# Transposing the attention probabilities of layer one by VectorE in 32x32 squares and a DRAM scratch in place of TensorE

## The chip, the cores and the metric

One core of one Trainium2 chip runs the whole program. The metric is the device time of one execution in microseconds (us), shown as the median of three runs. The core has a matrix engine (TensorE, PE in the profile), a vector engine (VectorE, DVE), an activation engine (ScalarE, ACT), a general engine (GpSimd, POOL), a queue that only issues transfers (SyncE, SP), and 16 DMA engines between DRAM and the on-chip memory (SBUF). TensorE writes to PSUM.

## What is computed

Two transformer layers over one sequence of 256 tokens with 2048 channels, all in float32. Layer one has a convolution branch and an attention branch with 16 heads of 64 channels over 2 key/value heads. The attention looks at a window of 128 tokens in blocks of 128. Cut to what the change touches:

```python
scores = einsum("bnqkgd,bnskd->bnkgqs", q, kk) * scale       # per block of 128 queries
scores = where(valid, scores, NEG_INF)
m = maximum(max(scores, -1), sink)
p = exp(scores - m)
denom = sum(p, -1) + exp(sink - m)
out = einsum("bnkgqs,bnskd->bnqkgd", p / denom, vv)
y_attn = out * silu(a_gate)
y = concat([y_conv, y_attn]) @ w_out + b_out
```

The convolution branch (31 taps per channel over 1024 channels, then a layer norm over the channels) runs in the same stretch of the kernel. Layer two (sparse attention, linear attention, cross attention, feed-forward) follows and is not touched.

## The kernel before

The time is laid out in *steps*. A step multiplies two k-tiles of 128 rows of a weight matrix with the 256 tokens. Each weight is split into a high and a low float32r part, so that a product takes three matmuls (lines 385 to 387 with 512 columns, 430 to 432 with the result turned and 256 columns). Columns of weights make groups of 8 steps: cm0 and cm1 (steps 0 to 15, convolution inputs), q0, q1 (16 to 31), kv (32 to 39), cm2, cm3 (40 to 55), ag0, ag1 (56 to 71, attention gate), ga0, ga1 (72 to 87, convolution gate), then the output matrix (wo, from 88).

Every engine has its instructions in an order written by hand, by step, and waits for semaphores. What is said of a step p:

- SP loads the weights four chunks of two steps ahead (`raw`).
- ScalarE casts the high part of step p+3 first (`split_hi`, line 446), when TensorE has ended step p-1.
- VectorE then makes the low part of step p+3 (`split_lo` by `keep_up`, line 461) and does what belongs to its *turn* p, in this order: inputs of the convolution, `normalize`, `softmax`, the gate, and at the end some taps of the convolution (`conv`, lines 2041 and 2045): 3 a turn in steps 40 to 63, 4 in steps 64 to 82. The 248 taps just fill these turns. All waits are inside the turns, so what stands behind a waiting instruction waits too.
- TensorE multiplies step p and then runs the small pieces of attention and convolution that are due. At the end of step 83 (`LN`) it sums the convolution over the channels (`channel_parts`, line 991), which waits for all 248 taps (`s_conv`).

The attention runs over 8 pairs of heads; pair u has its scores at step 44 + 3u (`pair_slot`). The constants say how many steps later the rest follows:

```python
SM, EX, PT, PV, NM = 1, 2, 3, 5, 7
GATE = [G["ag1"]["s0"] + 3, G["ga0"]["s0"] + 2]
```

`scores(u)` (lines 942, 945) writes PSUM. One step later VectorE's `softmax(u)` adds the mask and finds the maxima (lines 2057 to 2063). Two steps later ScalarE's `exps(u)` leaves the probabilities in `sS` (line 1513). Three and four steps later TensorE transposes the three 128x128 blocks of each head (`probs_T`, line 955), and ScalarE copies them from PSUM to `pT` (`probs_copy`, line 1523). Five and six steps later TensorE multiplies them with the values (`pv`, lines 965 to 968), and seven steps later VectorE divides (`normalize`, lines 2069 to 2072). At steps 67 and 74 (`GATE`) VectorE multiplies with the gate, and one step later TensorE transposes the gated rows (`build_pe`, line 308).

The feed-forward part of layer two already transposes its hidden rows another way: VectorE turns 128x512 in squares of 32x32 (line 2700), GpSimd issues eight writes to a DRAM scratch `turned` (line 879), waits for all of them, and issues one read back (line 883).

Of the kernel before, what the change touches and what calls it, by code (L numbers as in the profile page):

```python
# [29 lines left out]
P = 128  # L30
# [46 lines left out]
def stack_kernel(nc, a, out):  # L77
# [83 lines left out]
    with ExitStack() as ctx:  # L161
# [320 lines left out]
        pT = put("pT", 190, [P, 2, 3 * P])  # L482
# [38 lines left out]
        s_pt = sem("probs_transposed")  # L521
        s_pTc = sem("probs_T_ready")
# [273 lines left out]
        def _(pool):  # L796
# [59 lines left out]
            window_mask()  # L856
            pool.wait_ge(s_xl, built("mem", KT))
# [35 lines left out]
        SM, EX, PT, PV, NM = 1, 2, 3, 5, 7  # L893
        GATE = [G["ag1"]["s0"] + 3, G["ga0"]["s0"] + 2]
# [10 lines left out]
        def _(pe):  # L905
# [43 lines left out]
            def probs_T(u, h):  # L949
                n = 2 * u + h  # L950
                pe.wait_ge(s_exp, u + 1)
                if n >= 1:
                    pe.wait_ge(s_pTc, n)
                for j in range(3):
                    last = pe.transpose(ps_m[2][:, j * P:(j + 1) * P], sS[:, 2 * (u % 2) + h, j * P:(j + 1) * P], ident[:])  # L955
                last.then_inc(s_pt, 1)

            def pv(u, h):
                n = 2 * u + h
                pe.wait_ge(s_pTc, n + 1)  # L960
# [4 lines left out]
                pe.matmul(ps_m[3][:, o:o + HD], pT[:, h, 0:P], v_sb[:, 0, k:k + HD], start=True, stop=True)  # L965
                o += P
                pe.matmul(ps_m[3][:, o:o + HD], pT[:, h, P:2 * P], v_sb[:, 0, k:k + HD], start=True, stop=False)
                pe.matmul(ps_m[3][:, o:o + HD], pT[:, h, 2 * P:], v_sb[:, 1, k:k + HD],
                          start=False, stop=True).then_inc(s_pv, 1)

            def attn_slot(p):
                if p in pair_slot:
                    scores(pair_slot[p])
                for h in range(2):
                    if p - PT - h in pair_slot:
                        probs_T(pair_slot[p - PT - h], h)
# [23 lines left out]
            def before_y(u):  # L1000
                if u == 0:
                    pe.wait_ge(s_yat, 1)
                    pe.wait_ge(s_sm, HEADS // 2)
                if u == 2:
                    pe.wait_ge(s_yat, 2)
                    pe.wait_ge(s_pTc, HEADS)
# [469 lines left out]
        def _(act):  # L1476
# [41 lines left out]
            def probs_copy(u, h):  # L1518
                n = 2 * u + h
                act.wait_ge(s_pt, n + 1)  # L1520
                if n >= 2:
                    act.wait_ge(s_pv, n - 1)
                act.copy(pT[:, h, :], ps_m[2][:, 0:3 * P]).then_inc(s_pTc, 1)

            def attn_slot(p):
                for h in range(2):
                    if p - PT - 1 - h in pair_slot:
# [1230 lines left out]
```

## Time and profile before

| | |
|---|---|
| median of three runs | 1616.67 us (1613.57 to 1616.75) |
| span of the profiled execution, first to last instruction | 1611.6 us |
| the profiled execution's own time | not given apart from its span; the median is 5.1 us above the span |
| TensorE busy | 1601.1 us (99%) |
| VectorE busy | 1052.7 us (65%) |
| ScalarE busy | 784.8 us (49%) |
| GpSimd busy | 93.9 us (6%) |
| granted TensorE clock | 1.000 |
| DMA | 320.52 MB, 199 GB/s in the mean |

The profile is of one execution. Its rows give a start in us from the span's beginning, a duration, the engine, the source line and the operation with the tile that is written and those that are read; in square brackets stands how long the engine was idle before, and what ended that. Matmuls are pipelined and their ends are modelled, so the distance from one start to the next says what a matmul costs the queue. The chain is followed back from the last instruction to what released it each time.

### The profile page before, as it was taken

To read this page: it belongs to the slowest core of one execution; us is meant where nothing else is said; L and a number is where in the kernel's file an instruction comes from. 1 tells how busy PE (TensorE), PEld (TensorE's weight loads), DVE (VectorE), ACT (ScalarE), POOL (GpSimd) and SP (SyncE) were. 2 spreads that over 40 slices of the span, in tenths; PEclk is the share of its full clock that TensorE was granted. 3 is DMA by queue.
4 is the path that set the end of the run, shared out by engine and by line. 5 is a ranking of instruction groups with operands and counts; after the bars stand their busy time and mean duration, and the time that the engine had idled before them with its cause. 6 is when DMAs were issued, how large, how long until landed. Compare 5 with 4: busy or idle time off the path is not lost.

```text
span 1611.6 us, 23663 instructions
## 1 busy us (share of the span) xinstructions
PE 1601.1 (99%) x8869; PEld 1361.1 (84%) x8869; DVE 1052.7 (65%) x1485; ACT 784.8 (49%) x1096; POOL 93.9 (6%) x155
## 2 busy tenths in 40 slices
PE   8999999999999999999999999999999999999999
PEld 8999889888877988788888888888888888888887
DVE  5989898878765767976666655555554555555544
ACT  4346664654544565664464644444443344444432
POOL 3000000000100000000000011111100001111100
PEclk9999999999999999999999999999999999999999
DMA  9555444858676553458654566666666556666663
GB/s 294 186 167 180 148 147 164 304 187 290 200 264 205 145 178 123 128 166 294 195 180 149 168 230 210 223 220 211 218 197 197 194 185 233 209 225 217 211 205 108
DMA packets 173403, 320.52 MB, mean 199 GB/s; under 512 B 7459, under 2 KB 43601, under 8 KB 172160
## 3 DMA queue, kind: packets, MB, share of 16 engines
q1 hardware_dynamic: 167184, 298.05, 56.5%
q0 software_dynamic: 6128, 21.23, 3.8%
q8 instruction: 61, 1.00, 0.3%
q14 instruction: 30, 0.25, 0.0%
HBM read 306.66 MB, written 12.58 MB: 198 GB/s over the span
## 4 chain that ended last, share of the span: by engine, by line
PE 98%; DMA 1%; issue 1%; POOL 0%; DVE 0%; ACT 0%; DVEq 0%; ACTq 0%; POOLq 0%
PE ps_g L385 26%; PE ps_g L387 26%; PE ps_g L386 26%; PE ps_g L430 4%; PE ps_g L431 4%; PE ps_g L432 4%; PE ps_m L308 1%; PE ps_m L1099 0%; PE ps_m L1157 0%; PE ps_m L955 0%; PE ps_m L1080 0%; POOL turned L879 0%; DMA hnT<-turned 0%; PE ps_g L405 0%; PE ps_g L404 0%
## 5 line engine op out<-in xcount | busy, mean ns | idle before, releaser
L461 DVE TENSOR_TENSOR lo<-raw,hi 128x1024 fp32r<-128x1024 f32 (+3 forms) x551 | 650.9, 1185 | 467.0 <-ACT hi L446 461.6
L446 ACT CAST hi<-raw 128x1024 fp32r<-128x1024 f32 (+3 forms) x551 | 561.7, 1021 | 725.7 <-PE ps_g L387 630.4
L385 PE MATMUL ps_g<-hi,aH 128*128 128x512 f32 (+3 forms) x1376 | 529.3, 385 | 0.0
L387 PE MATMUL ps_g<-hi,aL 128*128 128x512 f32 (+3 forms) x1376 | 519.9, 378 | 0.0
L386 PE MATMUL ps_g<-lo,aH 128*128 128x512 f32 (+3 forms) x1376 | 519.3, 377 | 0.0
L385 PEld LDWEIGHTS ps_g<-hi,aH 128*128 128x128 f32 x1376 | 258.8, 188 | 49.3 <-issue 3.6
L387 PEld LDWEIGHTS ps_g<-hi,aL 128*128 128x128 f32 x1376 | 258.6, 188 | 48.6
L386 PEld LDWEIGHTS ps_g<-lo,aH 128*128 128x128 f32 x1376 | 259.0, 188 | 45.9 <-issue 0.5
L430 PE MATMUL ps_g<-aH,hi 128*128 128x256 f32 x512 | 148.0, 289 | 1.2 <-DVE lo L455 1.2
L431 PE MATMUL ps_g<-aL,hi 128*128 128x256 f32 x512 | 145.9, 285 | 0.0
L432 PE MATMUL ps_g<-aH,lo 128*128 128x256 f32 x512 | 145.8, 285 | 0.0
L385 PE MATMUL ps_g<-hi,guH 128*128 128x512 f32 x336 | 130.8, 389 | 0.5 <-DVE guL L2706 0.5
L386 PE MATMUL ps_g<-lo,guH 128*128 128x512 f32 x336 | 130.7, 389 | 0.0
L387 PE MATMUL ps_g<-hi,guL 128*128 128x512 f32 x336 | 130.7, 389 | 0.0
L879 POOL DMA_DIRECT2D turned<-hb x88 | 64.5, 741 | 637.7 <-DVE hb L2700 637.5
L430 PEld LDWEIGHTS ps_g<-aH,hi 128*128 128x128 f32 x512 | 99.2, 194 | 2.8 <-DVE aL L337 1.6
L2045 DVE SCALAR_TENSOR_TENSOR cT<-hT,convw,cT 128x256 f32<-128x256 f32 x240 | 101.0, 478 | 0.0
L431 PEld LDWEIGHTS ps_g<-aL,hi 128*128 128x128 f32 x512 | 99.3, 194 | 0.0
L432 PEld LDWEIGHTS ps_g<-aH,lo 128*128 128x128 f32 x512 | 99.2, 194 | 0.0
L385 PEld LDWEIGHTS ps_g<-hi,guH 128*128 128x128 f32 x336 | 63.1, 188 | 13.9 <-DVE guL L2706 0.9
L387 PEld LDWEIGHTS ps_g<-hi,guL 128*128 128x128 f32 x336 | 63.1, 188 | 13.2
L386 PEld LDWEIGHTS ps_g<-lo,guH 128*128 128x128 f32 x336 | 63.1, 188 | 13.0
(418 smaller groups left out, 1340.6 us busy)
## 6 DMA issues: line engine op xcount, KB each, us to landing
raw<-in_w_gu_dram SPq DMA_DIRECT2D x88, 1024.0 KB, 5.1
raw<-in_w_in_dram SPq DMA_DIRECT2D x60, 1024.0 KB, 5.0
raw<-in_w_down_dram SPq DMA_DIRECT2D x44, 1024.0 KB, 5.1
raw<-in_w_out_dram SPq DMA_DIRECT2D x32, 1024.0 KB, 5.1
raw<-in_w_in_dram SPq DMA_DIRECT2D x42, 512.0 KB, 5.0
raw<-in_w_ck_dram SPq DMA_DIRECT2D x8, 1024.0 KB, 5.4
raw<-in_w_cv_dram SPq DMA_DIRECT2D x8, 1024.0 KB, 5.5
turned<-hb POOLq DMA_DIRECT2D x88, 64.0 KB, 4.4
```

The costliest lines, as they stand in the source:

```text
L308: last = pe.transpose(build_bank(name, u)[:, (2 * k + t) * P:(2 * k + t + 1) * P], src(2 * u + k, t), ident[:])
L385: pe.matmul(dst, xh, wh, start=first, stop=False)
L386: pe.matmul(dst, xh, wl, start=False, stop=False)
L387: last = pe.matmul(dst, xl, wh, start=False, stop=final)
L430: pe.matmul(dst, wh, aH[:, kk, :], start=first and ct % 2 == 0, stop=False)
L431: pe.matmul(dst, wh, aL[:, kk, :], start=False, stop=False)
L432: last = pe.matmul(dst, wl, aH[:, kk, :], start=False, stop=final and ct % 2 == 1)
L446: act.copy(step_view(hi, s), raw_view(s)).then_inc(s_hi, 1)
L461: dve.tensor_tensor(step_view(lo, s), raw_view(s), step_view(hi, s).bitcast(F32), ALU.subtract).then_inc(s_lo, 1)
L879: pool.dma_start(turned[:, :, :, t, q, :].rearrange("b r k c -> r k b c"), hb[32 * q:32 * q + 32, t, :].rearrange("r (k b c) -> r k b c", ...
L2045: dve.scalar_tensor_tensor(out=cT[:, ct, :], in0=src, scalar=w, in1=cT[:, ct, :], op0=ALU.mult, op1=ALU.add).then_inc(s_conv, 1)
```

## The change

The probabilities of a pair, 128 queries by 768 (two heads, three blocks of 128 keys), are transposed on VectorE in 32x32 squares by one instruction from `sS` to a new tile `sB` (`probs_blocks`, three steps after the scores). That leaves the squares in place and only turns each. GpSimd then issues four writes, one for each 32 rows, that put the squares in turned order into a DRAM scratch `turned1`, in pieces of 32 numbers (128 bytes); when all four are stored it issues one read of 128 rows of 768 numbers into `pT`. TensorE's `probs_T` and ScalarE's `probs_copy` are gone. `pT`, `sB` and `turned1` hold two pairs each. The products come 8 and 9 steps after the scores instead of 5 and 6, the division 10 instead of 7, and the second gate at step 77 instead of 74. What TensorE multiplies is otherwise the same.

```diff
--- before.py
+++ after.py
@@ -479,7 +479,9 @@
         kT = put("kT", 157.25, [P, KVH, T])
         v_sb = put("v_sb", 159.25, [P, TT, P])
         sS = put("sS", 160.25, [P, 4, 3 * P])
-        pT = put("pT", 190, [P, 2, 3 * P])
+        pT = put("pT", 190, [P, 2, 6, P])
+        sB = put("sB", 196, [P, 2, 6 * P])
+        turned1 = nc.dram_tensor("turned1", (2, 4, 32, 6, 4, 32), F32, kind="Internal").ap()
         k_dup = put("k_dup", 163.25, [P, TT, KVH, 2, HD])
         mx = put("mx", 166.25, [P, HEADS, 2])
         den = put("den", 166.375, [P, HEADS, 2])
@@ -518,8 +520,9 @@
         s_sc = sem("scores")
         s_sm = sem("scores_shifted")
         s_exp = sem("exp_done")
-        s_pt = sem("probs_transposed")
-        s_pTc = sem("probs_T_ready")
+        s_pb = sem("probs_blocks_transposed")
+        s_pw = sem("probs_blocks_stored")
+        s_pr = sem("probs_T_loaded")
         s_pv = sem("pv_done")
         s_yn = sem("pv_normalized")
         s_yat = sem("attn_gated")
@@ -854,6 +857,19 @@
             pool.dma_start(bgate[:], a["b_nsa_gate_2"][0].partition_broadcast(P)).then_inc(s_par, 16)
             pool.memset(hT[:, :, 0:TAPS - 1], 0.0).then_inc(s_pad, 1)
             window_mask()
+            for u in range(HEADS // 2):
+                pool.wait_ge(s_pb, u + 1)
+                if u >= 2:
+                    pool.wait_ge(s_pr, 16 * (u - 1))
+                for q in range(4):
+                    pool.dma_start(turned1[u % 2, :, :, :, q, :].rearrange("b r x c -> r x b c"),
+                                   sB[32 * q:32 * q + 32, u % 2].rearrange("r (x b c) -> r x b c", x=6, b=4)
+                                   ).then_inc(s_pw, 16)
+                pool.wait_ge(s_pw, 16 * 4 * (u + 1))
+                if u >= 2:
+                    pool.wait_ge(s_pv, 2 * u - 2)
+                pool.dma_start(pT[:, u % 2].rearrange("p x t -> p (x t)"),
+                               turned1[u % 2].rearrange("b r x q c -> (b r) (x q c)")).then_inc(s_pr, 16)
             pool.wait_ge(s_xl, built("mem", KT))
             pool.dma_start(kept_hi, keysH[:]).then_inc(s_kept, 16)
             for h in range(2):
@@ -890,8 +906,8 @@
         after_kv = G["kv"]["s0"] + 8
         KT_AT = after_kv + 2
         pair_slot = {after_kv + 4 + 3 * u: u for u in range(HEADS // 2)}
-        SM, EX, PT, PV, NM = 1, 2, 3, 5, 7
-        GATE = [G["ag1"]["s0"] + 3, G["ga0"]["s0"] + 2]
+        SM, EX, TB, PV, NM = 1, 2, 3, 8, 10
+        GATE = [G["ag1"]["s0"] + 3, G["ga0"]["s0"] + 5]
         LN = G["ga1"]["s0"] + 3
         first_wo = G["wo0first"]["s0"]
         nsa_units = {3 + 2 * u if u < 7 else 10 + u: u for u in range(2 * QH)}
@@ -946,34 +962,22 @@
                                      start=True, stop=True)
                 last.then_inc(s_sc, 1)
 
-            def probs_T(u, h):
-                n = 2 * u + h
-                pe.wait_ge(s_exp, u + 1)
-                if n >= 1:
-                    pe.wait_ge(s_pTc, n)
-                for j in range(3):
-                    last = pe.transpose(ps_m[2][:, j * P:(j + 1) * P], sS[:, 2 * (u % 2) + h, j * P:(j + 1) * P], ident[:])
-                last.then_inc(s_pt, 1)
-
             def pv(u, h):
-                n = 2 * u + h
-                pe.wait_ge(s_pTc, n + 1)
+                pe.wait_ge(s_pr, 16 * (u + 1))
                 if u >= 1:
                     pe.wait_ge(s_yn, u)
                 k = u // (HEADS // KVH // 2) * HD
                 o = (u % 2) * T + h * HD
-                pe.matmul(ps_m[3][:, o:o + HD], pT[:, h, 0:P], v_sb[:, 0, k:k + HD], start=True, stop=True)
+                p0, p1, p2 = [pT[:, u % 2, 3 * h + j, :] for j in range(3)]
+                pe.matmul(ps_m[3][:, o:o + HD], p0, v_sb[:, 0, k:k + HD], start=True, stop=True)
                 o += P
-                pe.matmul(ps_m[3][:, o:o + HD], pT[:, h, P:2 * P], v_sb[:, 0, k:k + HD], start=True, stop=False)
-                pe.matmul(ps_m[3][:, o:o + HD], pT[:, h, 2 * P:], v_sb[:, 1, k:k + HD],
+                pe.matmul(ps_m[3][:, o:o + HD], p1, v_sb[:, 0, k:k + HD], start=True, stop=False)
+                pe.matmul(ps_m[3][:, o:o + HD], p2, v_sb[:, 1, k:k + HD],
                           start=False, stop=True).then_inc(s_pv, 1)
 
             def attn_slot(p):
                 if p in pair_slot:
                     scores(pair_slot[p])
-                for h in range(2):
-                    if p - PT - h in pair_slot:
-                        probs_T(pair_slot[p - PT - h], h)
                 for h in range(2):
                     if p - PV - h in pair_slot:
                         pv(pair_slot[p - PV - h], h)
@@ -1003,7 +1007,6 @@
                     pe.wait_ge(s_sm, HEADS // 2)
                 if u == 2:
                     pe.wait_ge(s_yat, 2)
-                    pe.wait_ge(s_pTc, HEADS)
 
             for g in groups[:11]:
                 for j in range(g["ns"]):
@@ -1515,17 +1518,7 @@
                     last = act.activation(esk[:, n, :], mx[:, n, :], ACT.Exp, bias=sinks[:, n:n + 1])
                 last.then_inc(s_exp, 1)
 
-            def probs_copy(u, h):
-                n = 2 * u + h
-                act.wait_ge(s_pt, n + 1)
-                if n >= 2:
-                    act.wait_ge(s_pv, n - 1)
-                act.copy(pT[:, h, :], ps_m[2][:, 0:3 * P]).then_inc(s_pTc, 1)
-
             def attn_slot(p):
-                for h in range(2):
-                    if p - PT - 1 - h in pair_slot:
-                        probs_copy(pair_slot[p - PT - 1 - h], h)
                 if p - EX in pair_slot:
                     exps(pair_slot[p - EX])
 
@@ -2052,7 +2045,7 @@
                     link(dve.tensor_scalar(nsk[:], sinks[:], -1.0, None, ALU.mult))
                 dve.wait_ge(s_sc, u + 1)
                 if u >= 2:
-                    dve.wait_ge(s_pt, 2 * u - 2)
+                    dve.wait_ge(s_pb, u - 1)
                 for h in range(2):
                     last = dve.scalar_tensor_tensor(out=sS[:, b + h, :], in0=ps_m[h][:, 0:3 * P], scalar=HD ** -0.5,
                                                     in1=mask1[:], op0=ALU.mult, op1=ALU.add)
@@ -2062,6 +2055,13 @@
                 link(dve.tensor_reduce(two[:, :, 1], sS[:, b:b + 2, P:], AX_X, ALU.max, negate=True))
                 dve.tensor_tensor(two, two, nsk[:, 2 * u:2 * u + 2].unsqueeze(2).to_broadcast([P, 2, TT]),
                                   ALU.min).then_inc(s_sm, 1)
+
+            def probs_blocks(u):
+                b = 2 * (u % 2)
+                dve.wait_ge(s_exp, u + 1)
+                if u >= 2:
+                    dve.wait_ge(s_pw, 16 * 4 * (u - 1))
+                dve.transpose(sB[:, u % 2], sS[:, b:b + 2, :].rearrange("p h c -> p (h c)")).then_inc(s_pb, 1)
 
             def normalize(u):
                 two = slice(2 * u, 2 * u + 2)
@@ -2142,6 +2142,8 @@
                     normalize(pair_slot[p - NM])
                 if p - SM in pair_slot:
                     softmax(pair_slot[p - SM])
+                if p - TB in pair_slot:
+                    probs_blocks(pair_slot[p - TB])
                 for h in range(2):
                     if p == G[f"ag{h}"]["s0"] + 8:
                         evac_gate(h)
```

On TensorE, the pieces behind the matmuls of step 53 (scores of pair 3). Before, with the transposes of pair 2 (L955) and the second product of pair 1 (L965 to L968):

```order
L942 MATMUL ps_m<-kT,qT 128x128 x2
L945 MATMUL ps_m<-kT,qT 128x256 x2
L955 MATMUL ps_m<-ident,sS 128x128 x3
L965 MATMUL ps_m<-v_sb,pT 128x64
L967 MATMUL ps_m<-v_sb,pT 128x64
L968 MATMUL ps_m<-v_sb,pT 128x64
```

Changed (lines of the changed kernel), where the product is that of pair 0:

```order
L958 MATMUL ps_m<-kT,qT 128x128 x2
L961 MATMUL ps_m<-kT,qT 128x256 x2
L972 MATMUL ps_m<-v_sb,pT 128x64
L974 MATMUL ps_m<-v_sb,pT 128x64
L975 MATMUL ps_m<-v_sb,pT 128x64
```

The transposes are gone from here, and those of a step without scores too; the products belong to the pair before.

On VectorE, from the maxima of one pair to the next division. Before:

```order
L2063 TENSOR_TENSOR mx<-mx,nsk 128x4
L2045 SCALAR_TENSOR_TENSOR cT<-hT,convw,cT 128x256 x3
L461 TENSOR_TENSOR lo<-raw,hi 128x1024
L2045 SCALAR_TENSOR_TENSOR cT<-hT,convw,cT 128x256 x3
L461 TENSOR_TENSOR lo<-raw,hi 128x1024
L2045 SCALAR_TENSOR_TENSOR cT<-hT,convw,cT 128x256 x3
L461 TENSOR_TENSOR lo<-raw,hi 128x1024
L2069 TENSOR_TENSOR den<-den,esk 128x4
```

Changed, at the same place (there the first division comes one pair later):

```order
L2056 TENSOR_TENSOR mx<-mx,nsk 128x4
L2038 SCALAR_TENSOR_TENSOR cT<-hT,convw,cT 128x256 x3
L461 TENSOR_TENSOR lo<-raw,hi 128x1024
L2038 SCALAR_TENSOR_TENSOR cT<-hT,convw,cT 128x256 x3
L461 TENSOR_TENSOR lo<-raw,hi 128x1024
L2064 STREAM_TRANSPOSE sB<-sS 128x768
L2038 SCALAR_TENSOR_TENSOR cT<-hT,convw,cT 128x256 x3
L461 TENSOR_TENSOR lo<-raw,hi 128x1024
L2069 TENSOR_TENSOR den<-den,esk 128x4
```

The new transpose stands ahead of the taps of its turn and of the next low part.

On GpSimd, whose queue had nothing between its masks and the stores of the memory's operand, the rows between these two now are, eight times:

```order
L865 DMA turned<-sB 192x4x32 x4
L871 DMA pT<-turned 128x768
```

`turned` in these rows is `turned1`.

## Rows read from the trace of the kernel before

**Rows 1.** The page: the span, and the chain that ended last by engine.

```profile
span 1611.6 us, 23663 instructions
PE 98%; DMA 1%; issue 1%; POOL 0%; DVE 0%; ACT 0%; DVEq 0%; ACTq 0%; POOLq 0%
```

**Rows 2.** Busy time by stretch: length, PE, PEld, DVE, ACT, POOL, clock, DMA share, GB/s.

```profile
143.50:201.50 58.00, 58.00 (x413) 51.57 (x412) 52.60 (x106) 37.83 (x85) 0.00 (x0) 1.00 0.45 147
201.50:269.00 67.50, 67.50 (x471) 62.05 (x469) 67.09 (x133) 36.42 (x58) 0.00 (x0) 1.00 0.47 151
```

**Rows 3.** The chain in order of time (start, us, what): transposes, and scores.

```profile
143.56 0.48 PE ps_m L955 x3
146.91 0.33 PE ps_m L955 x3
...
188.04 0.42 PE ps_m L942 x4
...
199.32 0.42 PE ps_m L942 x4
```

**Rows 4.** Order of time on TensorE at step 83's end (start, us, engine, line).

```profile
268.67 0.28 PE L431 MATMUL ps_g<-aL,hi 128*128 128x256 f32 x1
268.79 0.28 PE L432 MATMUL ps_g<-aH,lo 128*128 128x256 f32 x1
269.00 1.07 PE L991 MATMUL ps_m<-cT,ones 128*32 128x256 f32 x16
```

**Rows 5.** Order of time on VectorE: turn 82, its split and last taps.

```profile
266.01 1.22 DVE L461 TENSOR_TENSOR lo<-raw,hi 128x1024 fp32r<-128x1024 f32 x1
267.15 1.67 DVE L2045 SCALAR_TENSOR_TENSOR cT<-hT,convw,cT 128x256 f32<-128x256 f32 x4
```

**Rows 6.** Order of time on VectorE: every row with idle time, 143.5 to 269.

```profile
152.95 1.22 DVE L461 TENSOR_TENSOR lo<-raw,hi 128x1024 fp32r<-128x1024 f32 x1 [0.43 <-ACT hi L446]
...
163.15 1.23 DVE L461 TENSOR_TENSOR lo<-raw,hi 128x1024 fp32r<-128x1024 f32 x1 [0.22 <-ACT hi L446]
...
166.44 1.22 DVE L461 TENSOR_TENSOR lo<-raw,hi 128x1024 fp32r<-128x1024 f32 x1 [0.87 <-ACT hi L446]
...
174.77 1.23 DVE L461 TENSOR_TENSOR lo<-raw,hi 128x1024 fp32r<-128x1024 f32 x1 [0.68 <-ACT hi L446]
176.99 0.88 DVE L2020 SCALAR_TENSOR_TENSOR hT<-ps_g,cols,stg 128x256 f32<-128x256 f32 x2 [0.99 <-ACT stg L1492]
...
187.56 1.22 DVE L461 TENSOR_TENSOR lo<-raw,hi 128x1024 fp32r<-128x1024 f32 x1 [0.94 <-ACT hi L446]
...
200.49 1.23 DVE L461 TENSOR_TENSOR lo<-raw,hi 128x1024 fp32r<-128x1024 f32 x1 [0.64 <-ACT hi L446]
```

**Rows 7.** Order of time on VectorE in the feed-forward part: two transposes, the next.

```profile
934.55 1.31 DVE L2700 STREAM_TRANSPOSE hb<-hn 128x512 f32<-128x512 f32 x2
...
935.78 2.38 DVE L461 TENSOR_TENSOR lo<-raw,hi 128x1024 fp32r<-128x1024 f32 x2
```

**Rows 8.** GpSimd there in order of time; landing of the writes, the read.

```profile
936.15 5.91 POOL L879 DMA_DIRECT2D turned<-hb  x8 [189.64 <-DVE hb L2700]
...
947.34 0.56 POOL L883 DMA_DIRECT2D hnT<-turned  x1 [5.28 <-DMA turned<-hb]
...
DMA to landing us min/median/max: 2.3/4.5/5.7
...
DMA to landing us min/median/max: 5.8/5.8/5.8
```

**Rows 9.** Order of time on TensorE at the kernel's start.

```profile
8.44 0.55 PE L430 MATMUL ps_g<-aH,hi 128*128 128x256 f32 x1 [1.24 <-DVE lo L455]
...
13.27 0.41 PE L431 MATMUL ps_g<-aL,hi 128*128 128x256 f32 x1
13.48 0.36 PE L432 MATMUL ps_g<-aH,lo 128*128 128x256 f32 x1
```

**Rows 10.** Order of time on ScalarE ahead of the sigmoid of cm3.

```profile
174.75 1.28 ACT L1492 ACT_TABLE_LOAD   x1
```

## The prediction

> **What bounds the kernel now.** I read the page first: the span is 1611.6 us, and the chain that ended last runs over TensorE for 98% of it [rows 1]. So anything taken off TensorE shortens the kernel, unless another engine then makes TensorE wait. The second view, the busy time by stretch, says which engine that would be here (TensorE itself is busy throughout, at a granted clock of 1.00). Between 143.5 and 201.5 us (steps 48 to 62) VectorE is busy 52.60 of 58.00 us, and between 201.5 and 269 us (to the end of step 83) 67.09 of 67.50 [rows 2]. The stage that is changed is thus the one where VectorE has the least left.
>
> The third view, the order of time around 269 us, shows where the two meet. TensorE's last matmul of step 83 starts at 268.79, and after it the sums over channels (L991) start at 269.00 [rows 4]; these wait for all 248 convolution taps. VectorE's last group of taps starts at 267.15 and ends 1.67 us later, at 268.82 [rows 5]. A matmul of this shape takes 0.12 us of the queue (268.67 to 268.79 is the spacing [rows 4]), so TensorE reaches the sums at 268.91: VectorE is ready 0.09 us earlier. There is no slack here. The time of the whole kernel is set at this point by whichever of the two comes last, and after it TensorE goes on densely in either case.
>
> **The change part by part.**
>
> Removed from TensorE: 48 transposes, in 16 groups of three. On the chain a group behind the scores counts 0.48 us and one alone 0.33 us [rows 3]. There are 8 of each: 8 x 0.81 = 6.5 us. Without any wait TensorE would reach the end of step 83 at 268.91 - 6.5 = 262.4.
>
> Removed from ScalarE: 16 copies of 128x384. ScalarE is not on the chain, and I count nothing for them, except that its exponentials may start sooner behind VectorE's maxima, which is part of the idle time below.
>
> Added to VectorE: 8 transposes of 128x768 in squares. The nearest rows are the transposes in the feed-forward part: two of 128x512 start at 934.55, and the next instruction starts at 935.78 [rows 7], so 1.23 / 2 = 0.615 us each. The split L461 takes 266.01 to 267.15, 1.14 us, for 1024 columns [rows 5]. If both have the same pace, 512 columns are 1.14 - 0.615 = 0.525 us and 0.09 is fixed. For 768 columns that gives 0.79 + 0.09 = 0.88 us, and 8 x 0.88 = 7.0 us. Taken wholly in proportion (0.615 x 1.5 = 0.92) it would be 7.4. They stand ahead of the taps of their step in VectorE's queue, so every later split and tap waits behind them.
>
> What of these 7.0 us finds idle time: from the first transpose to the end of the taps VectorE has seven idle gaps, 0.43, 0.22, 0.87, 0.68, 0.99, 0.94 and 0.64 us, together 4.77 [rows 6]; after 200.49 there is none. Six of them (3.78) end with ScalarE's cast of the next weights, which itself waits for TensorE or stands behind the exponentials. When VectorE is late and TensorE early, these vanish. The seventh, 0.99, ends with the sigmoid behind a table load of 1.28 us [rows 10], which comes after the cast that VectorE has also just used; it moves along with it, and I let only 0.2 of it vanish. So VectorE ends the taps 7.0 - 4.0 = 3.0 us later, at about 271.9.
>
> TensorE, there at 262.4 if nothing held it, therefore loses all of the 6.5 us in waits, and 3.0 us more: 9.5 us in all, spread over the places where it needs VectorE (the weights' low parts, the gated rows of step 68 and 78, the normalized pair before each product) and ending at the sums of step 83. Behind the sums everything follows in the old order and spacing, and TensorE has no later wait that could swallow 3 us. **Sum: +3.0 us**, with 0.1 for the semaphore from the last tap to the sums: +3.1. Bounds: all 4.77 us of idle time taken and nothing else, +2.3; none of it taken, +7.0.
>
> Added to GpSimd and the DMA queues: per pair four writes with 768 pieces of 128 bytes and one read. In the feed-forward part eight writes of 512 such pieces occupy GpSimd from 936.15 for 5.91 us, land up to 5.7 us after issue, and the read is issued at 947.34, which is 11.2 us after the first; it lands 5.8 us later [rows 8]. An issue of 512 pieces takes 5.91 / 8 = 0.74 us and the read's, of 128 rows, 0.56; at that slope 768 pieces take 0.86, and four issues some 3.5 us. With 5 us to land and 0.56 for the read, GpSimd is taken for some 9 us a pair. Pairs are 11.28 us apart (188.04 to 199.32 [rows 3]), or 10.5 without the transposes. From transpose to loaded operand it is 3.5 + 5 + 5.6 = 14 us. The products moved from step 5 to step 8 behind the scores, which is five steps after VectorE's turn: 5/3 x 10.5 = 17.5 us, less what VectorE lags. So it fits, with little over, and I count nothing for it. The bounds are 0 and the first rival's price. Weights are not held up: the DMA engines are busy 0.45 and 0.47 of these stretches [rows 2], and the same kind of traffic runs in the feed-forward part with TensorE on the chain.
>
> SP's wait for the last product (ahead of the rows of the layer norm) falls 3 steps later, at step 74, but stands behind loads that are issued past step 88: nothing. The second gate and its transposes move from steps 74 to 77 and 75 to 78; they are needed at step 90, and cost TensorE the same 8 transposes there: nothing.
>
> Weighed against a rule: a square-wise transpose here costs 0.88 / 6 = 0.15 us for 128x128, and TensorE's cost 0.11 to 0.16 on the chain [rows 3], so the work is not made cheaper; it is moved to the engine that has none to spare. The Trainium skill (VectorE: DVE Perf Modes, Rules for kernel authors) advises TensorE for a 128x128 transpose if its result may be in PSUM, which speaks against this change. Its table of transpose paths gives 311 ns for VectorE in bf16; by that estimate 48 of them would be 14.9 us and the sum +11, but the rows of this trace have half of it.
>
> **The rivals.**
>
> *GpSimd's round becomes the bound (slower still).* If a pair occupies GpSimd as long as a round of the feed-forward part, 11.2 + 0.56 = 11.8 us [rows 8], it is longer than the 10.5 us of three steps, and the pairs queue. The first transpose ends near 144.5 (TensorE's first stood at 143.56 [rows 3]); the eighth read is then issued at 144.6 + 11.2 + 7 x 11.8 = 238.4 and lands at 244; with two products and one step (4.1 us), and the cast and so on, VectorE's turn 75 starts at 249. From there to the end of the taps are eight turns of a split and four taps, 2.8 us each (266.01 to 268.82 [rows 5]), and the gate, the low parts of the gated rows and the normalizing, 2048 columns and some small instructions, 3 us by L461's pace: 274, or +5. Each us more per round adds 7. It decides from 11.5 us. For it: pieces of 128 bytes, and each write 1.5 times as large. Against: only four issues in place of eight, and three quarters of the pieces.
>
> *TensorE's clock falls during the waits.* At the start of the kernel the matmuls that follow its first waits stand 0.21 us apart for 256 columns (the 1.2 GHz level), from 8.44 to 13.48 [rows 9], where 0.12 is the rule later (the 2.4 GHz level [rows 4]). 24 matmuls at 0.09 more are 2.2 us. If 9.5 us of waits bring this once or twice in this stage, it is +5 to +7.5. Against: the waits come in pieces of 1 to 2 us. The Trainium skill (TensorE: Matmul & The Clock Gate, Why this matters for your kernels) warns of idle gaps between bursts of matmuls in just this sense; no gap inside the kernel before shows it.
>
> *The saving comes through (faster).* If the transposes cost VectorE so little that its taps end no later than TensorE needs them, up to 6.5 us come off: 1610.2. The point where it turns is a price of (4.0 - 3.2) / 8 = 0.1 us per transpose for a gain of over 0.2%, and 0.5 for no loss. Rows 7 have 0.6 for a smaller one. It would need the taps not to be what VectorE ends with.
>
> *It evens out.* If more idle time vanishes than I let, or the wait at step 83 is shorter, it is 0 to +2.
>
> **How the numbers follow.** The span of the profiled execution is 1611.6 us [rows 1], and the median of the three runs 1616.67, 5.1 more, which I take as what lies around the span and leave as it is: 1616.67 + 3.1 = 1619.8. About 0.2% (3.2 us) is what a measurement of this kernel can tell from no change, and my sum stands right at it. Chances: VectorE bound, +2.3 to +4.5: 0.62, half of it over 3.2. GpSimd's round, +5 and more: 0.15. The clock: 0.08. Evens out: 0.10. Saving comes through: 0.05. So slower 0.31 + 0.15 + 0.08 = 0.54, same 0.31 + 0.10 = 0.41, faster 0.05. The range of 8 in 10 leaves out the saving, half of what evens out, and GpSimd's round beyond +8: 1617.2 to 1625.
>
> **What would show it.** Right: VectorE without a gap from about 150 us to the last tap, which ends near 272; TensorE with new waits between step 52 and 83, some 9 us in all, named as waits on VectorE (L461's low parts, the gate, the normalizing, the taps), and the sums at 272; transposes of 0.88 to the next start. Wrong: sums before 268 (then a term of VectorE is too large), TensorE waiting for the load of pT in most pairs (then GpSimd's round is the bound), or matmuls 0.2 us apart for 256 columns after a wait.

## The result, and the profile after

| | before | after |
|---|---|---|
| median of 21 runs each | 1614.62 us | 1617.59 us |
| lowest and highest | 1613.11 to 1617.45 us | 1614.87 to 1619.11 us |
| span of the profiled execution | 1611.6 us | 1616.7 us |

The ratio after to before is 1.0015, with a 95% interval of 1.0009 to 1.0021: 1.5 to 3.4 us slower. TensorE is relieved, and the kernel is a little slower. The shift is real, and its middle lies below the 0.2% at which the prediction drew its line; the upper end of the interval is just above it. The first median of before, 1616.67, was of three runs only.

The page of the changed kernel, its span and its chain by engine, answers to [rows 1]:

```profile
span 1616.7 us, 23588 instructions
PE 90%; DVE 7%; issue 1%; ACT 1%; DMA 1%; POOL 0%; DVEq 0%; ACTq 0%; POOLq 0%
```

The chain ran over TensorE for 98% before. Now 7% of it (some 113 us) are VectorE's: it has gone over to the other engine for the stretch of the change. The busy times by stretch (columns as in [rows 2]) say the same:

```profile
143.50:201.50 58.00, 57.84 (x386) 50.24 (x385) 56.59 (x111) 33.77 (x75) 22.28 (x28) 1.00 0.67 214
201.50:269.00 67.50, 63.95 (x441) 58.77 (x440) 67.05 (x131) 33.36 (x52) 9.80 (x13) 0.97 0.56 183
```

VectorE has gone from 52.60 to 56.59 of 58.00 us in the first stretch and is full in the second; TensorE, full before, now stands idle for 3.7 us of the two. VectorE in order of time (start, us, what; idle time in brackets): the first turning and what follows it, the one gap of more than 0.2 us that is left up to the last tap, and the last taps.

```profile
143.44 0.97 DVE L2064 STREAM_TRANSPOSE sB<-sS 128x768 f32<-128x768 f32 x1
144.34 1.24 DVE L2038 SCALAR_TENSOR_TENSOR cT<-hT,convw,cT 128x256 f32<-128x256 f32 x3
145.49 1.22 DVE L461 TENSOR_TENSOR lo<-raw,hi 128x1024 fp32r<-128x1024 f32 x1
...
175.74 0.88 DVE L2013 SCALAR_TENSOR_TENSOR hT<-ps_g,cols,stg 128x256 f32<-128x256 f32 x2 [0.82 <-ACT stg L1495]
...
269.17 1.67 DVE L2038 SCALAR_TENSOR_TENSOR cT<-hT,convw,cT 128x256 f32<-128x256 f32 x4
```

A turning costs 144.34 - 143.44 = 0.90 us of the queue. Of the seven gaps of [rows 6] only the one behind the sigmoid is left, 0.82 long. The last taps end at 269.17 + 1.67 = 270.84, where they ended at 268.82 [rows 5]. TensorE waits for them there. Its row at the sums of step 83, and its waits from 143 to 285 us (total, times, longest):

```profile
270.98 1.07 PE L995 MATMUL ps_m<-cT,ones 128*32 128x256 f32 x16 [0.92 <-DVE cT L2038]
```

```profile
PE ps_m L972 <- DVE q_sb L2072: 2.0, 2, 1.9
PE ps_m L308 <- issue: 1.7, 1, 1.7
PE ps_m L995 <- DVE cT L2038: 0.9, 1, 0.9
```

The sums start 1.98 us later than at 269.00 [rows 4]: TensorE has 48 transposes less to do and is later. It waits in three kinds of places: for the normalized pair before a product, for the gated rows (L308, where the profile shows no releaser; the wait ends at 220.89, and VectorE's multiplication with the gate ends at 220.79), and for the taps. All three are VectorE's. For the low parts of the weights, which the prediction also named, it does not wait.

GpSimd in order of time for the first pair, then how long the writes (first line) and the reads (second) took to land, which answers to [rows 8]:

```profile
145.07 3.49 POOL L865 DMA_DIRECT2D turned<-sB  x4 [129.49 <-DVE sB L2064]
153.19 0.58 POOL L871 DMA_DIRECT2D pT<-turned  x1 [4.63 <-DMA turned<-sB]
155.36 3.44 POOL L865 DMA_DIRECT2D turned<-sB  x4 [1.59 <-DVE sB L2064]
...
DMA to landing us min/median/max: 2.5/4.0/6.4
...
DMA to landing us min/median/max: 3.1/3.7/5.9
```

This round is 153.19 + 0.58 - 145.07 = 8.7 us; the eight take 6.0 to 9.8. Between rounds GpSimd waits for VectorE's next turning, except once, ahead of the third, where it is itself just free; no wait of VectorE for GpSimd shows.

### The profile page after: what moved, and what is told of

It is laid out like the page before. It is cut to its first block, busy times and chain, and to the rows that moved or that the text cites. A ratio compares the mean times of both kernels' runs of the same rounds, so it can differ in the third digit from the quotient of the medians.

```text
span 1616.7 us, 23588 instructions
## 1 busy us (share of the span) xinstructions
PE 1601.8 (99%) x8821; PEld 1359.8 (84%) x8821; DVE 1058.4 (65%) x1493; ACT 778.1 (48%) x1080; POOL 127.1 (8%) x195
## 4 chain that ended last, share of the span: by engine, by line
PE 90%; DVE 7%; issue 1%; ACT 1%; DMA 1%; POOL 0%; DVEq 0%; ACTq 0%; POOLq 0%
PE ps_g L385 25%; PE ps_g L387 25%; PE ps_g L386 25%; PE ps_g L430 3%; PE ps_g L431 3%; PE ps_g L432 3%; DVE cT L2038 2%; DVE lo L461 2%; PE ps_m L308 1%; PE ps_m L1102 0%; DVE sB L2064 0%; DVE sS L2050 0%; PE ps_m L1160 0%; PE ps_m L1083 0%; POOL turned L895 0%
```

## The experiments

The theory: VectorE's queue up to the last tap sets when TensorE can go on at step 83, so that what TensorE saves is lost in waits and VectorE's added time, less what idle time it takes up, is the loss. The rivals: the way over GpSimd and the scratch (or the later values) is the cost; the cost is the half clock after waits; TensorE's saving would be worth its full size by itself. Each kernel is compared with the kernel before on the same chip; beside the ratio stands the start of the sums of step 83, 269.00 before and 270.98 after. Up to the split ahead of the first turning's place all kernels do the same, and yet this split starts between 141.67 and 142.94 in their profiled executions (142.61 before, 142.30 after). A shift at the sums is therefore counted from this split, whose start stands in brackets: the change is 2.3 us later, where the starts as they are differ by 1.98.

**The turning made short.** `dve.transpose(sB[:, u % 2, 0:32], sS[:, b, 0:32])` in place of the 768 columns.

> The changed kernel with VectorE turning only the first 32 of the 768 columns of a pair (the rest of what is stored and read back is zeros, so most of layer one's attention output is left out); the stores, the read and every wait stay. If VectorE's queue up to the last convolution tap sets the end of step 83, it gets 8 x (0.88 minus an estimated 0.15 to 0.25) = 5 to 6 us back: the last tap ends 3 to 4 us before that of the kernel before, and the time is 3 to 4 us under the kernel before (ratio 0.9975 to 0.998). If GpSimd's round of stores and read sets it, nothing is won: 2 us above, as the change itself. If the granted clock in the waits of TensorE sets it, it stays above the kernel before too.

Ratio 0.9978 (0.9969 to 0.9987), 3.5 us under the kernel before. TensorE at the sums:

```profile
265.81 1.07 PE L996 MATMUL ps_m<-cT,ones 128*32 128x256 f32 x16 [0.92 <-DVE cT L2039]
```

Everything else of the change is still there, the four writes, the read, the products three steps later, and the loss of 2.3 us has become a gain of 3.4 us at the sums (split at 142.87). So VectorE's turning is the price. Even now TensorE waits for the taps (0.92), so not all that it saves comes through: the theory's own bound. The rival GpSimd falls.

**The values later.**

```diff
-        SM, EX, TB, PV, NM = 1, 2, 3, 8, 10
-        GATE = [G["ag1"]["s0"] + 3, G["ga0"]["s0"] + 5]
+        SM, EX, TB, PV, NM = 1, 2, 3, 9, 11
+        GATE = [G["ag1"]["s0"] + 3, G["ga0"]["s0"] + 6]
```

> The changed kernel with the values multiplied 9 instead of 8 steps after the scores, the normalization 11 instead of 10, and the second gate one step later. If VectorE's queue sets the end, the waits of TensorE only move: 1.5 to 2.6 us above the kernel before, as the change itself (2.0 between its runs' groups). If it is the waits on the values' way (the two of 1.9 and 1.7 us at 214.91 and 220.89 in the changed kernel's trace), up to 3.6 us come back: 1.6 us under the kernel before to 0.

Ratio 1.0015 (1.0006 to 1.0024), as the change itself.

```profile
270.06 1.07 PE L995 MATMUL ps_m<-cT,ones 128*32 128x256 f32 x16 [0.45 <-DVE cT L2038]
```

Still the taps end last, 1.5 us later at the sums than before (split at 142.14). The 0.8 us against the change is VectorE's gap behind the sigmoid, which is closed here. TensorE waits for the normalized pair as in the change, here 3.6 us in two waits where it was 2.0. The waits for the values are where TensorE loses time, but not why.

**TensorE's transposes left out, nothing in their place.** The calls of `probs_T` are gone; ScalarE's copies and VectorE's softmax wait for the exponentials instead.

> The kernel before with TensorE's 48 transposes of the probabilities left out and nothing put in their place (ScalarE still copies the same tiles, which hold other data, so layer one's attention output is wrong). If VectorE bounds the stretch, the 6.5 us of TensorE's time come through only as far as VectorE has idle time to give up (4.0 us of the seven gaps): 3 to 4.2 us under the kernel before. If TensorE's saving were worth its full size, 6.5 us. If VectorE's idle time cannot be taken up at all, 0 to 1 us.

Ratio 0.9988 (0.9979 to 0.9997), 1.9 us under the kernel before.

```profile
266.30 1.07 PE L988 MATMUL ps_m<-cT,ones 128*32 128x256 f32 x16 [0.49 <-DVE cT L2042]
```

2.8 us earlier at the sums (split at 142.73), with a wait for the taps; I had expected 3 to 4.2 in the time. What TensorE had to give shows in its order of time, where VectorE does not hold it yet: the scores of three pairs, first of this kernel, then of the kernel before.

```profile
175.03 0.49 PE L942 MATMUL ps_m<-kT,qT 64*128 64x128 f32 x4
...
185.67 0.49 PE L942 MATMUL ps_m<-kT,qT 64*128 64x128 f32 x4
...
196.32 0.49 PE L942 MATMUL ps_m<-kT,qT 64*128 64x128 f32 x4
```

```profile
176.69 0.49 PE L942 MATMUL ps_m<-kT,qT 64*128 64x128 f32 x4
...
187.97 0.49 PE L942 MATMUL ps_m<-kT,qT 64*128 64x128 f32 x4
...
199.25 0.49 PE L942 MATMUL ps_m<-kT,qT 64*128 64x128 f32 x4
```

The pairs are 10.64 us apart here and 11.28 before: 0.64 us a pair, 8 x 0.64 = 5.1 us, and not the 6.5 of the prediction. Of these 5.1, 2.8 come through, because VectorE does not end its taps sooner. The rival of the full saving falls.

**Both turnings.** The kernel before, with VectorE's eight turnings added and read by nobody.

> The kernel before, TensorE's transposes and their order kept, with VectorE's eight turnings of 128 x 768 added at the place where the change has them; their output is read by nobody. If VectorE's queue sets the end, the removal on TensorE is worth nothing and this is as slow as the change or a little slower: 2 to 3.1 us above the kernel before. If the change's loss comes from the way over GpSimd and the scratch or from the later values, this is at 0 to 1 us; if both engines' work adds up, 7 us.

Ratio 1.0025 (1.0016 to 1.0034), 4.0 us. The sums, and TensorE's only wait in the stretch:

```profile
271.69 1.07 PE L994 MATMUL ps_m<-cT,ones 128*32 128x256 f32 x16
```

```profile
PE ps_m L308 <- issue: 1.9, 1, 1.9
```

3.6 us later at the sums (split at 141.67), without GpSimd, scratch or later values. So the change's loss is there with TensorE's work kept: the removal bought some 1.3 us at the sums. VectorE's last tap ends at 270.59, 2.7 later than before counted from the split. TensorE came last here, 1.1 us behind it, after the one wait of 1.9 us, which ends at 246.16, and a stretch at the lower clock behind that wait (granted 0.86 from 244 to 248 and 0.71 from 248 to 252, by which I estimate 1.7 us lost; 1.9 + 1.7 is the whole shift). So in this kernel, unlike in the change, the clock does cost about 1 us at the sums.

**Taps on GpSimd.** If VectorE is the bound, relief of it should turn the change into a gain. The last channel tile's first 12 (or 16) taps go to GpSimd, as `tensor_scalar` and `tensor_tensor` pairs behind its four writes; VectorE's remaining taps are reordered.

> The changed kernel with the first 12 taps of the last channel tile (256 columns each) given to GpSimd, which does them while its stores land (pairs 3 to 7), each as a product and a sum; VectorE goes on from the 13th, its 236 taps in another order. If VectorE's queue sets the end, 12 x 0.33 to 0.48 = 4.0 to 5.8 us of it are gone and the stretch ends 2.0 to 3.8 us before that of the kernel before (the short turning reached 3.2): ratio 0.998 to 0.999. If GpSimd's sums come late, or hold VectorE up, or make its stores late, the time is 2 us or more above the kernel before.

> The same with 16 taps on GpSimd. If VectorE's queue sets the end, 5.3 to 7.7 us of it are gone: 3 to 5.5 us under the kernel before, with TensorE's own work (6.5 us less than before) as the floor. If GpSimd becomes the bound, it is slower than the kernel with 12.

> The kernel before, with TensorE's transposes, and the same 12 taps on GpSimd. TensorE is busy through the whole stretch there, so if both engines bound it alike, relief of VectorE alone is worth 0 to 1 us. If VectorE alone set the end of the kernel before, it is 4 us faster.

With 12: 1.0038 (1.0024 to 1.0051), sums at 274.05. With 16: 1.0085 (1.0071 to 1.0098). Counted from the split the sums are 4.7 and 12.2 us later than before (142.94 and 142.11). Both miss: slower, the second rival of the first text. VectorE does less and takes longer: its taps and splits in the changed kernel, then with 12 taps on GpSimd (count, busy us and mean ns),

```profile
L2038 DVE SCALAR_TENSOR_TENSOR cT<-hT,convw,cT 128x256 f32<-128x256 f32 x123 | 51.2, 474 | 0.0
L461 DVE TENSOR_TENSOR lo<-raw,hi 128x1024 fp32r<-128x1024 f32 x37 | 45.0, 1217 | 1.3 <-ACT hi L446 1.3
...
L2066 DVE SCALAR_TENSOR_TENSOR cT<-hT,convw,cT 128x256 f32<-128x256 f32 x112 | 50.0, 501 | 0.0
L461 DVE TENSOR_TENSOR lo<-raw,hi 128x1024 fp32r<-128x1024 f32 x37 | 47.2, 1275 | 1.4 <-ACT hi L446 1.3
```

Its order of time beside GpSimd's, in the kernel with 12:

```profile
183.63 1.62 DVE L2066 SCALAR_TENSOR_TENSOR cT<-hT,convw,cT 128x256 f32<-128x256 f32 x2
185.17 1.21 DVE L461 TENSOR_TENSOR lo<-raw,hi 128x1024 fp32r<-128x1024 f32 x1
186.31 1.74 DVE L2066 SCALAR_TENSOR_TENSOR cT<-hT,convw,cT 128x256 f32<-128x256 f32 x3
...
236.10 1.76 DVE L461 TENSOR_TENSOR lo<-raw,hi 128x1024 fp32r<-128x1024 f32 x1
```

```profile
183.62 0.74 POOL L876 TENSOR_TENSOR cT<-cT,tapped 128x256 f32<-128x256 f32 x1
184.45 0.98 POOL L874 TENSOR_SCALAR tapped<-hT,convw 128x256 f32<-128x256 f32 x1
185.51 1.47 POOL L876 TENSOR_TENSOR cT<-cT,tapped 128x256 f32<-128x256 f32 x1
```

Two taps took 1.62 us and three 1.74, where three take 1.24 (at 144.34 above); the split at 236.10 took 1.76. The one at 185.17 took its usual 1.21, and there GpSimd's sum beside it took 1.47 instead of 0.74: the delay can fall on either. A tap on GpSimd took some 2 us, and held VectorE up by more than it took off it. That is not all of the loss: TensorE also waits for the load of `pT`, 2.0 us in two waits with 12 taps and 5.7 us in one with 16, so GpSimd's stores came late too, and with 12 taps TensorE, not VectorE, came last at the sums. How the loss divides between the two was not tested.

The third kernel has the same 12 taps on GpSimd in the kernel before: ratio 1.0 (0.9991 to 1.0009), sums at 268.79, 0.4 us later counted from the split (141.96). VectorE's last taps there are

```profile
265.83 1.67 DVE L2072 SCALAR_TENSOR_TENSOR cT<-hT,convw,cT 128x256 f32<-128x256 f32 x4
```

and end at 267.50, 1.3 us ahead of the sums and only 0.7 sooner than before. So the expected relief of 4 us did not come about, and the kernel does not show what it would be worth. It shows that TensorE, which waits nowhere in this stretch, is a bound of its own: VectorE was done 1.3 us ahead and the sums were no sooner. With the transposes left out (2.8 us sooner) and with both turnings (3.6 us later) either engine's part in step 83 is shown.

**A split of the six blocks.** VectorE turns two blocks of each pair, TensorE four, with one copy of 512 columns by ScalarE (`BE` is 4):

```diff
+                for j in range(BE):
+                    last = pe.transpose(ps_m[2][:, j * P:(j + 1) * P], pair[:, j * P:(j + 1) * P], ident[:])
...
-                dve.transpose(sB[:, u % 2], sS[:, b:b + 2, :].rearrange("p h c -> p (h c)")).then_inc(s_pb, 1)
+                dve.transpose(sB[:, u % 2], sS[:, b:b + 2, :].rearrange("p h c -> p (h c)")[:, BE * P:]).then_inc(s_pb, 1)
```

> VectorE turns two of the six blocks of a pair, TensorE the other four as in the kernel before (one copy of 512 columns by ScalarE); stores and read carry the two alone. TensorE is rid of 2/6 of 6.5 = 2.2 us; a turning of 256 columns is put between 0.20 us (32 columns, measured) and 0.97 (768): 0.44, so VectorE gets about 2 us more than with the short turning, which ended 3.2 us before the kernel before: the stretch ends 1.2 us before it, and the time is 0.5 to 1.5 us under the kernel before (ratio 0.999 to 0.9997). If only TensorE counted, 2.2 us under it; if the way over GpSimd and the scratch or the later values cost something of their own, above it.

```profile
267.87 1.07 PE L1011 MATMUL ps_m<-cT,ones 128*32 128x256 f32 x16 [0.88 <-DVE cT L2063]
```

0.9 us earlier at the sums (split at 142.42), where 1.2 was expected: the theory predicts sizes between the ends, not only signs. In the time it is 0.9997 (0.9988 to 1.0006), which can't be told from no change. It is the best version found that leaves nothing out.

**The scaling on ScalarE.** VectorE keeps the reciprocals, ScalarE scales the products in four pieces; once in the change, once with three blocks on each engine, and then, for three and for two blocks, with the scaling a step later and the values, the division and the second gate a step later as well:

```diff
+                    if p - NM in pair_slot:
+                        scale_values(pair_slot[p - NM])
                     attn_slot(p)
```

> The changed kernel with the scaling of the values' output (8 x 0.42 us on VectorE) done by ScalarE in four pieces of 64 columns a pair. If VectorE's queue sets the end, about 8 x 0.34 = 2.7 us of it go: the stretch ends 0.7 us before that of the kernel before, the time is 0 to 1.5 us under it (ratio 0.999 to 1.0) and 2 to 3 us under the change. If TensorE's waits for the scaled values set it, they grow, as ScalarE comes behind VectorE: the time stays 2 us above the kernel before or more.

> Three blocks on each engine, and the scaling of the values' output on ScalarE. VectorE: 3.2 us before the kernel before with the short turning, plus 8 x about 0.37 = 3.0 us, less 2.7 for the scaling: 2.9 us before it; TensorE: 3.25 us less work. If the later of the two sets the end, the time is 2.0 to 3.2 us under the kernel before (ratio 0.998 to 0.9988). If ScalarE, which does the copies and the scaling, becomes late, it is at the kernel before or above.

> Three blocks on each engine, the scaling of the values' output on ScalarE, but a step after VectorE's reciprocals and behind the exponentials, so that ScalarE's queue does not stand before VectorE's; values, normalization and second gate one step later than in the change. VectorE: 3.2 us before the kernel before with the short turning, plus 8 x 0.37 = 3.0 us, less 2.7: 2.9 us before it; TensorE has 3.25 us less work. If the later of the two sets the end and the kernel of three blocks with the scaling in line was held up by ScalarE's 26 us of waits alone: the sums 2.3 to 3.1 us before those of the kernel before, and the time 1.5 to 3.1 us under it. If something else held it up, at the kernel before or above.

> The same with two blocks on VectorE and four on TensorE. VectorE: 1.1 us before the kernel before with two blocks (measured), and 2.7 less: 3.8 before it; TensorE has 2.2 us less work and so sets the end: the sums 2.0 to 2.2 us before those of the kernel before, the time 1 to 2.2 us under it. If VectorE's queue alone set the end, 3.8 us.

All four miss: 1.0020 (1.0011 to 1.0029), 1.0011 (1.0002 to 1.0020), 1.0050 (1.0037 to 1.0064) and 1.0034 (1.0022 to 1.0047). ScalarE does its instructions in the order written, and a wait ahead of the cast holds up the high parts of the weights, for which VectorE then waits. ScalarE's longest waits and VectorE's, from 140 to 285 us, in the first kernel (VectorE has 8.1 us in three such waits in the change):

```profile
ACT q_sb L1531 <- DVE rden L2082: 33.2, 8, 5.2
```

```profile
DVE lo L461 <- ACT hi L446: 12.2, 9, 3.6
```

and ScalarE's in the third:

```profile
ACT pT L1543 <- PE ps_m L990: 27.0, 6, 6.8
```

Moved a step on, the scaling hardly waits any more (1.1 us), but the copy to `pT` does: for the products (L990) of two pairs before, which must free its place and now come a step later. VectorE has less to do in all four than in the change, and yet they are 1.6 to 7.0 us later at the sums than the kernel before. That says nothing against VectorE's queue as the bound of the change; a third engine has come into the loop. Whether an order of ScalarE exists that gives the gain was not found.

## Why the prediction was right and wrong

Two steps of the prediction failed, both in size; the mechanism was right. The sum for VectorE's queue came to +3.1, because its term for idle time counted the lengths of the gaps alone; the sums start 2.3 us later. And the base to which the sum was added, 1616.67, took 5.1 us as lying around the span; it is 1.7 to 2.0.

**Right: which engine, which place.** VectorE's queue to the last tap, met by TensorE at step 83. The short turning (from 2.3 us later to 3.4 us earlier at the sums), the later values (no difference in the time) and both turnings together (3.6 us later without any of the rest) show it.

**Right in kind, too large: what TensorE saves goes into waits.** The 6.5 us were read from the chain's rows [rows 3], where a group of three counts 0.48 behind the scores and 0.33 alone. The spacing of the pairs, with and without them, says 0.64 a pair, 5.1 in all. As VectorE is the bound, the 1.4 us too many changed nothing in the sum, but they made the rival of the saving look richer than it was. Of the 9.5 us of waits that were forecast the profile shows 4.6 as idle time (3.7 and the 0.9 at the sums); 3.4 us at the lower clock account for another 1.7 by my estimate.

**Right: GpSimd's round.** Predicted 9 us a pair and counted nothing; it took 6.0 to 9.8, four issues 3.44 to 3.49 (predicted 3.5). The rival that it becomes the bound is out.

**Right: the price of a turning**, 0.90 for 0.88; 8 of them 7.2 for 7.0.

**Wrong: the term for idle time, and with it the size.** The prediction let 4.0 of the 4.77 us vanish, so 3.0 + 0.1 later. Of the gaps 3.95 us vanished (4.77 - 0.82), as said. But each gap that closes gives back more than its own length: an instruction with nothing behind it takes its full time, and one with a follower is overlapped by it at its end. The kernel before has ahead of the gap that ends at 187.56 [rows 6], in order of time on VectorE,

```profile
185.34 1.27 DVE L2045 SCALAR_TENSOR_TENSOR cT<-hT,convw,cT 128x256 f32<-128x256 f32 x3
```

three taps that take 1.27 us, and three with a split close behind,

```profile
143.76 1.27 DVE L2045 SCALAR_TENSOR_TENSOR cT<-hT,convw,cT 128x256 f32<-128x256 f32 x3
144.95 1.22 DVE L461 TENSOR_TENSOR lo<-raw,hi 128x1024 fp32r<-128x1024 f32 x1
```

which cost the queue 144.95 - 143.76 = 1.19. At 0.08 a gap, six closed gaps are 0.5. And three taps behind a turning cost 145.49 - 144.34 = 1.15, 0.04 less than behind a split, 0.3 for eight turnings. So 7.2 - 3.95 - 0.5 - 0.3 = 2.45 us; measured 2.3, counted from the split ahead of the first turning. That is the lower end of the prediction's bounds (+2.3), but not for its reason: 0.82 of the idle time is left, and the overlaps stand in its place. The 0.1 for the semaphore was not read from any row; from the last tap to the sums it is 270.98 - 270.84 = 0.14, and it was 0.18 before.

**Wrong: the chances.** The sum stood at 0.19%, right at the line of 0.2%, and 0.54 was put on the slower side, half of the likeliest case among it. Measured is +0.15%, with the upper end of the interval at 0.21%: it lies with "within 0.2%", which had 0.41. Had the bound +2.3 been seen as the likelier end, the likeliest case would have fallen on that side whole. GpSimd's round (0.15) was the other weight on the slower side, and did not happen. The interval came out 0.12% wide, so the line of 0.2% was coarser than the runs.

**Wrong: the base.** The 5.1 us between span and median were taken as lying around the span. In the runs of the changed kernel the time is 1.7 to 2.0 us above the span (1618.72 with 1616.7; 1615.2 with 1613.5). A span of 1611.6 so belongs to a time of some 1613.4, and the median of 1616.67 to other executions. The predicted 1619.8 is 2.2 us above the measured 1617.59 for this reason more than for the sum: on 1614.62, the median of more runs, the sum gives 1617.7. That this comes so near is in part luck: the medians differ by 3.0 us, of which 2.3 arise at the sums, and the rest goes with the executions at a lower granted clock (those at 1.000 are 2.2 apart, see the last section).

**Half right: the clock.** The rival said that waits would bring the lower clock, at +5 to +7.5. It did come behind two of them in the profiled execution, at 220.9 to 224.3 us (last section), but there VectorE is the bound: it has no gap of over 0.2 us from 176 us to the last tap, and TensorE at half speed only waits less. With both turnings it cost about 1 us. Its larger cost in this execution lies in layer two, where no wait stands ahead of it.

On the rule that was weighed, the Trainium skill (VectorE: DVE Perf Modes, Rules for kernel authors), TensorE for such a transpose: the result agrees, with 0.90 / 6 = 0.15 us for 128x128 on the engine that has no time to spare. Its table's 311 ns, an estimate of +11 us here, is not borne out.

## What to carry to other kernels

Where two engines meet within 0.1 us at one place, as here, work moved from the one to the other is worth what the receiver has idle, not what the giver saves: take the sum on the receiver's queue, and price each closed gap at its length and the overlap of the instruction ahead of it (0.08 us here). Of three ways to give the receiver time, one (GpSimd's arithmetic) slowed it and made its own stores late, and one (a wait at the head of ScalarE's queue) starved it; a split of the work in proportion did what the sum said. And compare spans with times of the same execution before a base is chosen.

## What the runs showed of the hardware

**The lower clock without a wait.** Busy times by stretch of the changed kernel (the last three columns are the granted clock, the DMA share and GB/s), around 222 us and in layer two:

```profile
222.00:224.00 2.00, 2.00 (x8) 1.71 (x7) 2.00 (x3) 1.07 (x2) 0.00 (x0) 0.50 0.27 92
...
508.00:510.00 2.00, 2.00 (x9) 1.90 (x10) 1.94 (x3) 0.00 (x0) 0.00 (x0) 0.50 0.99 334
...
512.00:514.00 2.00, 2.00 (x6) 1.59 (x5) 0.00 (x0) 0.00 (x0) 0.00 (x0) 0.50 0.00 0
```

0.50 of full speed is the 1.2 GHz level. The first follows TensorE's two waits, 1.86 us ending at 214.91 and 1.70 at 220.89. The second follows no wait: TensorE is busy throughout, with 32 short matmuls of 15 columns. Order of time on TensorE there, after and before:

```profile
505.03 4.36 PE L1136 MATMUL ps_m<-kcT,nqT 128*128 128x15 f32 x32
509.23 0.77 PE L385 MATMUL ps_g<-hi,aH 128*128 128x512 f32 x1
...
510.23 0.63 PE L387 MATMUL ps_g<-hi,aL 128*128 128x512 f32 x1
510.66 0.63 PE L385 MATMUL ps_g<-hi,aH 128*128 128x512 f32 x1
```

```profile
503.04 3.64 PE L1133 MATMUL ps_m<-kcT,nqT 128*128 128x15 f32 x32
506.53 0.49 PE L385 MATMUL ps_g<-hi,aH 128*128 128x512 f32 x1
```

The short ones took 4.20 us to the next start in place of 3.49, and the matmuls of 512 columns stand 0.43 apart, where it is 0.23 just ahead (504.57 to 504.80). From the short matmuls to the next transposes (at 509.40 before, 514.50 after) the changed kernel falls back by 3.1 us more, of the 5.1 us between the two spans. It does not take the change for this: the kernel before with taps on GpSimd, whose sums are at 268.79, has it too, with a clock of

```profile
508.00:510.00 2.00, 2.00 (x6) 1.52 (x6) 0.00 (x0) 0.00 (x0) 0.00 (x0) 0.50 0.01 3
```

The kernel before was run 75 times beside the first ten kernels: 34 at a mean granted clock of 1.000 (mean 1613.25 us), 30 at 0.999 (1614.54) and 11 at 0.998 (1616.92). The changed kernel's five runs at 1.000 have a mean of 1615.41, 2.2 above the 34, which is the shift of the sums; most of its others are at 0.997 and 0.998. The drop at 222 alone, 3.4 us at half speed, would make the mean 0.999, so the five do not have it in full, and their shift is the same: one more sign that it costs nothing there. Whether the change, by its later arrival in layer two, makes this drop more frequent stays open. The Trainium skill (TensorE: Matmul & The Clock Gate, Why this matters for your kernels) names idle gaps between bursts of matmuls; of the two drops here the one at 222 stands behind two idle gaps, of 1.86 and 1.70 us, and the one in layer two has none ahead of it.

**GpSimd's arithmetic holds VectorE up.** The rows above; a split of 1024 columns, 1.22 us alone [rows 5], took up to 1.76 us, and a tap 0.50 us in the mean instead of 0.47. The Trainium skill (GPSIMD Engine Reference, Specifications) says that the two share their interfaces to SBUF, with contention where VectorE has two inputs there; taps and splits have two, and the rows above agree.
